# The solution of a doubling recurrence accumulated in PSUM and copied out by ScalarE, in place of VectorE additions

## The diff under test

PE brings X into PSUM banks 0 and 1 with two products with the identity in the first step, and the products of every step are accumulated on what the banks hold. ScalarE copies the banks to X after every step. VectorE's five (four) additions are gone. In PE's program the wait for X stands behind the squares, where it stood ahead of them.

```diff
@@ mix_scalar
             for i in range(m["applied"] - 1):
                 slots.upto(12 + i)
                 act.wait_ge(sq_out.sem, sq_out.due(t, i + 1))
-                if i:
-                    act.wait_ge(ap_out.sem, ap_out.due(t, i))
                 ins = act.activation(pwT[:, i % 2, :, :], blocks(banks(2, 2), P), ACT.Copy)
                 if i < m["applied"] - 2:
                     ins = act.activation(pw[:, (i + 1) % 2, :, :], blocks(banks(4, 2), P), ACT.Copy)
                 ins.then_inc(sq_ready.sem, 1)
+                act.wait_ge(ap_out.sem, ap_out.due(t, i + 1))
+                act.activation(X, blocks(banks(0, 2), P), ACT.Copy).then_inc(x_ready.sem, 1)
+            slots.upto(16)
+            act.wait_ge(ap_out.sem, ap_out.due(t, m["applied"]))
+            act.activation(X, blocks(banks(0, 2), P), ACT.Copy).then_inc(x_ready.sem, 1)
             slots.upto(17)
@@ mix_vector
-            for i in range(m["applied"]):
-                slots.upto(12 + i)
-                if i == 0:
-                    dve.wait_ge(x0_ready.sem, x0_ready.due(t, 1))
-                dve.wait_ge(ap_out.sem, ap_out.due(t, i + 1))
-                dve.tensor_tensor(X, X, blocks(banks(0, 2), P), ALU.add).then_inc(x_ready.sem, 1)
             slots.upto(17)
@@ mix_tensor
                 if i:
                     pe.wait_ge(sq_ready.sem, sq_ready.due(t, i))
-                    pe.wait_ge(x_ready.sem, x_ready.due(t, i))
                 else:
                     pe.wait_ge(x0_ready.sem, x0_ready.due(t, 1))
...
+                if i:
+                    pe.wait_ge(x_ready.sem, x_ready.due(t, i))
+                else:
+                    for c in range(2):
+                        pe.matmul(bank(c), ident[:, :], X[:, 4 * c:4 * c + 4, :], start=True, stop=True)
                 for h in range(HEADS):
                     last = pe.matmul(ps[:, h // 4, (h % 4) * P:(h % 4 + 1) * P], powT(h), X[:, h, :],
-                                     start=True, stop=True)
+                                     start=False, stop=True, skip_group_check=True)
                 last.then_inc(ap_out.sem, 1)
```

## What the kernel has to compute

```python
def wkv_step(S, inp):
    r, w, k, v, a, b = inp
    sa = jnp.einsum('bhvk,bhk->bhv', S, a)
    S = S * w[:, :, None, :] + sa[..., None] * b[:, :, None, :] + v[..., None] * k[:, :, None, :]
    return S, jnp.einsum('bhvk,bhk->bhv', S, r)
```

```python
    u = jnp.take(down, expert, axis=0)
    act = jax.nn.gelu(jnp.einsum('thed,td->the', u, t), approximate=False)
    vv = jnp.take(up, expert, axis=0)
    return jnp.einsum('the,thed->td', gate * act, vv)
```

## Where the time went without the edit

| | before |
|---|---|
| median of 3 runs | 3831.85 us (3828.9 to 3833.67) |
| the profiled execution | 3838.85 us, its span 3837.1 us |
| PE busy | 2951.4 us (77%) |
| VectorE (DVE) busy | 2896.3 us (75%) |
| ScalarE (ACT) busy | 1221.1 us (32%) |
| GpSimd (POOL) busy | 1539.6 us (40%) |
| HBM traffic over the span | 367 GB/s |
| VectorE's additions to X, L878 | 44 of 1220 ns, 53.7 us |

### One profiled run, no edit

How to read it: one execution, slowest core, us unless ns; L and a number is a source line. 1 busy time by engine, 2 the same in 40 slices (tenths; PEclk the granted TensorE clock), 3 DMA queues, 4 the chain that set the end, 5 groups by cost and what they waited for, 6 DMA issues and landing times.

```text
span 3837.1 us, 42718 instructions
## 1 busy us (share of the span) xinstructions
PE 2951.4 (77%) x13712; PEld 1731.3 (45%) x13712; DVE 2896.3 (75%) x5915; ACT 1221.1 (32%) x3831; POOL 1539.6 (40%) x1323
## 2 busy tenths in 40 slices
PE   7999978778767886787778876877787778776546
PEld 4655636444543554354526452635263536352112
DVE  2221548789969886988798879887978799789785
ACT  2212132424322432343233323332424243323223
POOL 1333124334433443344334433543334334435544
PEclk9999988898889888988888889978978889888769
DMA  8324469999999999999999999999999999999998
GB/s 269 104 94 160 144 244 410 417 425 369 399 425 408 377 383 425 408 380 408 425 403 371 396 425 390 376 426 422 381 366 412 420 374 397 426 425 382 427 427 373
DMA packets 239124, 1409.31 MB, mean 367 GB/s; under 512 B 27427, under 2 KB 52771, under 8 KB 91430
## 3 DMA queue, kind: packets, MB, share of 16 engines
q0 software_dynamic: 170784, 1223.91, 77.3%
q1 hardware_dynamic: 57046, 164.97, 11.2%
q10 hardware_dynamic: 11072, 17.70, 1.3%
HBM read 1373.56 MB, written 34.17 MB: 367 GB/s over the span
## 4 chain that ended last, share of the span: by engine, by line
DVE 31%; PE 23%; DMA 20%; issue 7%; ACT 3%; POOL 2%; DVEq 0%; POOLq 0%; PEldq 0%
DMA ex_rows<-experts,mx_expert 19%; DVE ex_rows L1683 12%; PE mx_ps L1669 9%; DVE mx_acc L1693 5%; POOL ex_rows L1628 2%; DMA mx_ex<-w_out 2%; PE mx_ps L1076 2%; PE mx_ps L1083 2%; PE mx_ps L1040 1%; PE mx_ps L1079 1%; DVE mx_pqb L1434 1%; DVE mx_fac L1435 1%; PE mx_ps L1312 1%; DVE mx_pqb L1432 1%; PE mx_ps L1186 1%
## 5 line engine op out<-in xcount | busy, mean ns | idle before, releaser
L1628 POOL DMA_INDIRECT ex_rows<-experts,mx_expert x1152 | 1408.1, 1222 | 1919.6 <-PE mx_ps L1669 996.9
L1669 PE MATMUL mx_ps<-ex_rows,ex_diag 128*128 128x512 f32 x2572 | 1388.6, 682 | 440.9 <-ACT ex_diag L1649 433.3
L1683 DVE CUSTOM_DVE_ANT_0 ex_rows<-ex_rows,mx_acc 128x1024 f32<-128x1024 f32 x1152 | 1378.7, 1223 | 363.2 <-DMA ex_rows<-experts,mx_expert 342.0
L1669 PEld LDWEIGHTS mx_ps<-ex_rows,ex_diag 128*128 128x128 f32 x2572 | 517.3, 216 | 1160.1 <-issue 1153.1
L1639 ACT ACTIVATE ex_coef<-ex_coef 128x1 f32<-128x1 f32 x1152 | 223.3, 201 | 1924.4 <-DVE ex_coef L1683 1922.8
L1693 DVE SCALAR_TENSOR_TENSOR mx_acc<-ex_rows,ex_coef,mx_acc 128x1024 f32<-128x1024 f32 x509 | 653.4, 1284 | 25.8 <-ACT ex_coef L1642 11.8
L1492 PE MATMUL mx_ps<-pj_w,pj_hT 128*128 128x432 f32 x768 | 293.9, 541 | 5.5 <-ACT mx_acc L1505 4.7
L1642 ACT ACTIVATE ex_coef<-ex_coef,mx_gate 128x1 f32<-128x1 f32 x1152 | 282.5, 284 | 10.8
L1649 ACT ACTIVATE ex_diag<-cn_ident,ex_coef 128x128 f32<-128x128 f32 x643 | 242.5, 394 | 10.3
L1492 PEld LDWEIGHTS mx_ps<-pj_w,pj_hT 128*128 128x128 f32 x768 | 147.3, 195 | 138.6 <-issue 135.9
L1532 POOL TENSOR_TENSOR st_split<-mx_acc 128x432 f32<-128x432 f32 (+1 forms) x40 | 40.5, 1013 | 260.4 <-ACT mx_acc L1505 222.6
(11 more groups left out here) (321 smaller groups left out, 3706.4 us busy)
## 6 DMA issues: line engine op xcount, KB each, us to landing
mx_fac<-w_q SPq DMA_DIRECT2D x46, 512.0 KB, 12.8
mx_ex<-w_out SPq DMA_DIRECT2D x36, 512.0 KB, 9.7
mx_ex<-w_q SPq DMA_DIRECT2D x36, 512.0 KB, 19.0
ex_rows<-experts,mx_expert POOLq DMA_INDIRECT x1152, 14.7
proj_rows<-mx_acc ACTq DMA_DIRECT2D x48, 216.0 KB, 1.9
mx_p_cur<-w_q SPq DMA_DIRECT2D x19, 512.0 KB, 15.1
mx_xs<-w_q SPq DMA_DIRECT2D x19, 512.0 KB, 17.0
mx_fac<-w_out SPq DMA_DIRECT2D x18, 512.0 KB, 15.2
```

What stands on the lines that cost most here:

```text
L1628: pool.indirect_dma_start(rows[:, g % RING, :], None, A["experts"], bass.IndirectOffsetOnAxis(expert[:, t % 2, s:s + 1], 0))\
L1669: last = pe.matmul(bank(6 + c), diag[:, diags.due(t, n) % DIAGS, :], up[:, r, c * 512:(c + 1) * 512], start=n == 0, stop=n == len(on_pe(t) ...
L1683: dve.tensor_tensor_reduce(out=down[:, r, :], in0=down[:, r, :], in1=tn[:, :], scale=1.0, scalar=0.0, op0=ALU.mult, op1=ALU.add, accum_out ...
```

## On the chip

Run time went down by 0.77%.

The kernel after takes 3802.14 us (median of 4 runs, 3799.76 to 3808.01) against 3832.76 us: the ratio is 0.9923, with a 95% interval of 0.9907 to 0.9938. That is 31 us less where 17 us less were forecast, inside the range of 3797 to 3831 us.

What follows compares the result with a forecast made beforehand. PE's chain was taken to bound the doubling, with gathers near their highest rate: 41.5 us of waits less 11 for copies and 11 for identity products, about 20 us, less a few for the gather, gave 3815 us, range 3797 to 3831.

Steps and rivals of the forecast that it cites:

- 17 us less were forecast: Whole kernel: 3815 us predicted, from a gain of about 20 us less a few for tiles that run into the gather.
- That PE's chain sets the pace: Doubling stretch: PE's squares and applications, about 5% of the span, roughly 190 us, set the pace, not VectorE's additions as such.
- its waiting for X is the gain: PE's waits: 26.7 us ahead of finished-X reads, 11.3 us ahead of squares, 3.5 us ahead of applications would be taken off.
- 41.5 us before: PE's waiting for X in all, ahead of finished-X reads, squares and applications, which the change takes off the chain.
- the 11 us: ScalarE's last copies of X: about 1.2 us each with the handshake, nine tiles, giving about 11 us back.
- The identity products, taken as 1.2 us a tile: New on PE's path: two 512-column products of 0.6 us each per tile, 11 us over nine tiles.
- The forecast's sum of 20 us: PE's chain: 41.5 us of waits less 11 for copies and 11 for identity products, about 20 us gained.
- "I count little": VectorE, free of 54 us of additions and stops at each step, meets a gather near its highest rate; little gain counted.
- The way to the other side: ScalarE waits for each application, so coefficients, expert additions and free ring rows come a microsecond later, 44 steps; slower: chance 0.07.
- the 370 that the forecast read: Gathers in the prompt tiles' slices: 370 to 427 GB/s, leaving the DMA little room beyond.
- The 3848 us: Kernel time named if ScalarE's coefficients come a microsecond later in 44 steps, against a gain of 20; slower: chance 0.07.

## Review

### Why the prediction was right, and where it was short

- **The main cause.** PE waited 3.82 us for the finished solution in seven of the eight prompt tiles, because VectorE still had expert additions in hand when the last product was done; ScalarE, which was free at that moment, hands it over after 1.11 us. The stretch up to there became 19.7 us shorter over the eight tiles, and the stretch behind it, from the reads of the finished solution to the state transitions, 17.3 us (73.3 to 56.0 us), since TensorE's clock no longer falls there. With dead products in the old wait, and nothing else changed, the kernel took 3816.5 us against 3835.8 us: the solution came no earlier (270.7 us against 270.3 us up to there), but the stretch behind took 56.0 us, so this gain is the clock's. With the wait put back to 3.85 us in the new kernel, by longer copying on ScalarE, it took 3852.8 us against 3837.4 us for the kernel before.

- **That PE's chain sets the pace, and that its waiting for X is the gain: right.** The waits were put at 41.5 us before and about 11 us after; they measured 7.8 + 1.7 + 2.4 = 11.9 us after. That the two agree so well is partly luck: the 11 us were for nine last copies, which cost 7.8 us, and nothing was counted for waits between the steps. PE's idle time up to the reads of the solution fell by 29.5 us over the eight prompt tiles. With VectorE making the copies, so that the last wait was 3.9 us again, the kernel took 3840.5 us against 3835.8 us, no faster than before, although PE accumulated and no longer waited for X ahead of the squares.

- **The identity products, taken as 1.2 us a tile: mis-sized.** They took 1.72 us, 15.5 us over nine tiles in place of 11. The price was read from a row whose mean of 600 ns is one record; a float32 product of 512 columns makes two overlapping records here (the two products show as four records of 0.59 us). The forecast's sum of 20 us is 41.5 - 11.9 - 15.5 = 14 us with the measured terms.

- **The step that failed is what the sum left out: the clock.** It priced the 3.8 us wait at its own length. In the kernel before, the products behind the wait ran at a granted clock of 0.80, 0.57, 0.57 and 0.52 in four of the eight tiles, and in one of these tiles 64-column products began every 0.42 us, where in the new kernel they begin every 0.22 us: about half the rate, the lower of the clock's two levels, 1.2 GHz against 2.4 GHz. The windows of the stretch behind the wait, not of the doubling alone, would have shown it ahead of time: 11.9 us in one tile and 7.0 us in the next for the same products. The 14 us, these 17 us and some 4 us more, by which the products up to the solution are faster in two tiles where the clock rose from 0.93 and 0.95 to 1.00, make up the 35 us between the two profiled executions. The medians differ by 31 us; the profiled execution of the kernel before was 6 us above its median. So the direction and the range rest on a mechanism that was right, while about half of the gain came from one that the sum did not have. The Trainium skill, "TensorE: Matmul & The Clock Gate", section "What's actually happening", says that the throttled clock is the resting state and that activity lifts it; by that rule filling a wait with dead products pays, and the trace agrees, with 56.0 us behind the filled wait in place of 73.3 us.

- **What the clock did over the runs.** With last waits of 1.1 to 1.9 us (the kernel after; the old kernel with dead products; the new kernel with dead reductions and stops given to VectorE) the stretch behind was at full clock in every prompt tile, 56.0 us in all. With last waits of 3.8 to 3.9 us it took 67 to 95 us in all: 73.3 us before, 67.1 us with VectorE's copies, 70.5 us with the wait put back, and 94.7 us with the order of PE's wait changed alone. That last kernel shortened the doubling by 7 us and still took 3847.2 us against 3835.8 us. Why the clock falls in some tiles and not in others behind the same 3.82 us, these runs do not settle.

- **"I count little" for VectorE's relief from 54 us of additions, because the gather is near its highest rate: too low, and by another way than the gather.** With dead reductions and stops in the prompt tiles at the places of the old additions, the new kernel took 0.9951 of the time before in place of 0.9923, so about 11 us of the 31 hang on the relief; the two intervals overlap (0.9927 to 0.9976, 0.9907 to 0.9938), so its size is not settled. What shows of it runs through PE's chain: ScalarE waits for VectorE's dot products before it copies X, PE waits 1.88 us for the finished X in place of 1.11 us, and the doubling took 263.0 us in place of 250.6 us, while the whole span grew by 9.5 us only. This share and the waiting's are not separate sums: each was measured with the others in place.

- **The way to the other side, ScalarE's coefficients coming a microsecond late in each of 44 steps: it happened, and no loss shows.** VectorE's expert additions wait 34.7 us for coefficients in place of 11.8 us. VectorE's idle time in the doubling is the same, 270.3 - 231.0 = 39.3 us before and 250.6 - 211.3 = 39.3 us after, although its stops for PE's products are gone, so other waiting, that for coefficients among it, took back what the stops had cost. The gathers went on at 367 to 427 GB/s (the least before was 366 GB/s, not the 370 that the forecast read). The 3848 us named for this way do not follow from its own terms either: 3832 + 44 - 20 is 3856 us.

### What to carry to other kernels

Price a wait of TensorE by the products behind it as well: look at the granted clock and at the length of the same small products in the stretch that follows, tile by tile, before counting only the idle time. A result that a busy engine must hand over costs what that engine has in hand at the moment, so give the last step of a chain to an engine that is free just then, even if the work is no cheaper there. And an experiment that adds a tile must leave the DMA's targets where they were.

### What was not expected of the hardware

A new tile of 32 bytes, added to the new kernel as the target of dead reductions on VectorE and allocated ahead of the ring into which the rows are gathered, went with slower gathers: 319.2 ns for an 8 KB packet against 315.6 ns with the tile behind the ring, best slices of 417 to 420 GB/s against 424 to 427 GB/s in the kernel whose ring was not moved, and 3834.4 us (0.9997 of the kernel before) against 3816.5 us (0.9951). Other buffers that are allocated between the tile and the ring moved too, so that it is the ring's place is likely but not shown. The Trainium skill, "DMA: Bandwidth & Descriptors", section "How a descriptor splits into AXI transactions", says of reads that a descriptor that does not start at a 256-byte boundary has its first transaction start at the boundary below, and that the bytes ahead of its start, fetched and not used, still cost beats. No run here shows whether that holds for the ring, which is the side written: the traces have no addresses.

Dead products made a kernel faster: three 512-column products a tile, 2.74 us of work that nothing reads, took the time to 0.9950 of what it was.
